# Moving two square roots, one weight copy, one conditioning step and the top-key rounds in a two-layer hybrid trunk

## The chip, the cores and the metric

The kernel runs on one core of a Trainium2 chip. The metric is the device time of one execution in microseconds (us); lower is better. The engines each run their own instruction stream in order and meet only at semaphores: TensorE (PE: matmuls and transposes), ScalarE (ACT), VectorE (DVE), GpSimd (POOL, here mostly an issuer of DMAs) and SyncE (SP, which issues the weight DMAs).

## The reference, cut to what matters

Two layers, 256 tokens, width 1024. Each layer makes one projection of the normalised input and cuts it by columns for three token mixers:

```
cq, ckv, kr, qkv_b, qkv_c, iq, ik, iw, gate_logits = split_columns(h @ w_in)
A: q_a  = rms_norm(cq, g_cq) @ w_uq;  kv_a = rms_norm(ckv, g_ckv) @ w_ukv   # then 8 heads, rope, softmax
B: 4 heads, head-wise rms_norm of q and k, linear distance bias
C: score = sum_h relu(iq_h . ik) * iw_h                                     # 16 index heads
   idx   = top_k(score, 64)           # a query sees only these keys; 4 heads
merged = sum_i sigmoid(g_i) * y_i;  x = x + gate1 * (merged @ w_out)
x = x + gate2 * SwiGLU(...)
```

The shift, scale and gate vectors come from `silu(c) @ W_ada + b_ada`, a product that the kernel does on VectorE, one 1 MB tile at a time.

## The kernel before, in words

**Weights.** All weight matrices are cut into slabs of 128 x 2048 words (some are narrower), 73 per layer, which SP loads in order into a ring of three buffers `raw`. For each slab `s`, `hi(l, s)` (L1001, ScalarE) writes the rounded copy `w_hi`, and `lo(l, s)` (L1371, VectorE) the remainder `w_lo = raw - w_hi`; TensorE then makes three passes (hi x hi, hi x lo, lo x hi). TensorE can't begin a slab before its `lo`. Activations are split in the same way. Where such a copy stands in the ScalarE and VectorE programs is written out by hand, and so is everything else's order.

**The stage after the input projection.** TensorE's order is: gate slab 0; transposes of cq and ckv; gate slab 1; the three slabs of w_uq (`token_slab(S_UQ + j)`, L611 to L613), each followed by `index_scores(j)` (L748, L751: eight small matmuls, four heads at a time, into banks 4 to 7); the slab of w_ukv (`S_UKV`) into banks 0 to 3; `index_scores(3)`; gate slab 2 into bank 0 (L542 to L544); transposes for branches C and B; gate slabs 3 to 5; transposes of the A heads' queries (kind 0), gate slab 6, transposes of the A heads' keys (kind 1), and half of gate slab 7. These waits matter here:
- `index_scores(0)` waits until `gate_act(1)` has emptied bank 6 (`gate_out` 2).
- `index_scores(j)` waits for all of `index_relu(j - 1)` (`relu_done`), as it writes the same four banks.
- each chunk of w_ukv waits for the copy of the q result out of its bank (`uq_out`, L1197), which is scaled by the reciprocal rms of cq and so waits for `cq_rstd`.
- gate slab 2 waits for the first copy of the kv result (`ukv_out`, L1209).

**ScalarE's order there** (L1154 to L1215): squares and sums of cq and ckv (L1153); the rounded copy `y_hi` (L1158); `gate_act(0)` (a tanh, L1056); `hi(S_UQ + 1)`; `pair_squares(0)` (L1164); `gate_act(1)` (tanh); `hi(S_UQ + 2)`; a wait for `pair_sums(0)`; `pair_squares(1)`; `index_relu(0)` (L1179); `hi(S_UKV)`; the two square roots of the cq and ckv sums (L1186); `index_relu(1)`; the two square roots of the pair sums (L1191), each behind its `pair_sums`; `uq_out` (L1197); `hi(S_GATE1)`; `index_relu(2)`; squares of q (L1204); `hi(S_GATE1 + 1)`; `ukv_out` (L1209).

**VectorE's order there**: `pair_sums(0)` (L1546); `lo(S_UQ + 2)`; `index_sum(0)` (L1560, L1563); seven small operations on the rotary key (L1575 to L1582); `pair_sums(1)`; the reciprocal of the cq and ckv roots (L1586); `lo(S_UKV)`; `index_sum(1)`; `pair_norm(0)` (L1593 to L1595); `lo(S_GATE1)`; in layer 0 `ada_next()`, one tile of the conditioning product (two operations of L1378); `index_sum(2)`, and so on. The DMA of such a tile is issued by POOL, far ahead.

**Top keys.** `top_keys(t, rounds)` (L1615 and L1616) finds eight largest scores of every query per round and strikes them out: 8 rounds for tokens 0 to 127 (t = 0, 128 keys wide) and 8 for tokens 128 to 255 (t = 1, 256 wide). They are spread: five rounds of t = 0 stand between the copies of the turned queries (kind 0, L1664) and `lo(S_GATE1 + 7)`, then come the copies of the turned keys (kind 1, L1662).

**The heads.** 16 heads (4 of B, 8 of A, 4 of C) go through a software pipeline with step n. On VectorE a step is `scores_max(n)` (L1682), `normalize(n - 1)` (L1688, L1690), at odd n from 5 a `y_lo`, at n = 5, 10, 14 and 20 a `lo`, and then one piece of the top keys: two rounds of t = 0 at n = 0, one at n = 1, one round of t = 1 at each of n = 2 to 9, and at n = 10 two operations that make the mask `sel_nd` of branch C (L1714, L1715), which heads 12 to 15 need. On TensorE a step is `scores(n + 1)` (L808, L809), which waits for `scores_max(n - 1)` since it writes the same bank; `turn_p(n - 2)` (L818); `weigh_v(n - 3)` (L834); and at n = 1, 3, 5, 8, ... half a gate slab. ScalarE has the exponentials (L1251).

Of the kernel before, what the change touches and what calls it, by code (L numbers as in the profile page):

```python
# [10 lines left out]
ACT = mybir.ActivationFunctionType  # L11
# [13 lines left out]
Q_RANK, KV_RANK = 768, 256  # L25
# [33 lines left out]
S_GATE1 = S_UKV + 1  # L59
# [89 lines left out]
def slab_words(s):  # L149

    if S_B <= s < S_GATE0:
        return PB
    return 2 * Q_RANK if S_UQ <= s < S_UKV else SLAB


def gate_slab_no(g):

    return S_GATE0 + g if g < 2 else S_GATE1 + g - 2


def gate_bank(g):

    return 7 - g if g < 2 else (g + 1) % 3 if g < 6 else g - 5 if g < 8 else g % 2
# [43 lines left out]
def build(nc, x, c, ada, slabs, vec, gain_rows, const, out):  # L207
    with ExitStack() as ctx:
# [3 lines left out]
        def event(name, per_layer):  # L212
            return Event(ctx.enter_context(nc.semaphore(name)), per_layer)
# [26 lines left out]
        eps = small[:, 0:1]  # L240
        ssc = small[:, 1:5]
# [58 lines left out]
        def gate(g):  # L300
            if g < 6:
                at = [C_IQ, 1024, C_C][g // 2]
                return proj[:, g % 2, at:at + 512]
            return own[:, (g - 6) * 512:(g - 5) * 512]
# [58 lines left out]
        cq_ss = event("cq_ss", 4)  # L363
        cq_std = event("cq_std", 2)
        cq_rstd = event("cq_rstd", 1)
# [619 lines left out]
        def _(act):  # L985
# [8 lines left out]
            def hi(l, s):  # L994

                n, w = l * NS + s, slab_words(s)
                act.wait_ge(raw_in[n % RING].sem, 16 * (n // RING + 1))
                if n >= RING:

                    act.wait_ge(slab_used.sem, n - RING + 1)  # L1000
                nc.scalar.activation(w_hi[:, n % RING, 0:w], raw[:, n % RING, 0:w], ACT.Copy).then_inc(hi_ready.sem, 1)  # L1001
# [50 lines left out]
            def gate_act(l, g):  # L1052

                s = gate_slab_no(g)
                act.wait_ge(slab_used.sem, slab_used.at(l, s + 1))
                nc.scalar.activation(gate(g), bank[gate_bank(g)][:, :], ACT.Tanh, scale=0.5).then_inc(gate_out.sem, 1)  # L1056
# [17 lines left out]
            for l in range(DEPTH):  # L1074
                if l == 0:
# [28 lines left out]
                    for k in range(KT):  # L1104
# [6 lines left out]
                        if k >= 4:  # L1111
                            act.wait_ge(first_lo.sem, k - 3)
                        nc.scalar.activation(first_h[k % 4], first_xt[k], ACT.Identity, bias=mod[:, 0, SH1 + k:SH1 + k + 1],
                                             scale=coef[:, 0, k:k + 1]).then_inc(first_hs.sem, 1)
# [42 lines left out]
                for k in range(KT):  # L1157
                    nc.scalar.activation(y_hi[:, k, :], bank[k // 2][:, (k % 2) * T:(k % 2 + 1) * T], ACT.Copy,  # L1158
                                         scale=cols[:, l, R_GQ + k:R_GQ + k + 1]).then_inc(cq_hi.sem, 1)
# [3 lines left out]
                def pair_squares(kind, base):  # L1163
                    nc.scalar.activation(acc[:, 0:1024].rearrange("p (t n) -> p t n", t=TT),  # L1164
                                         proj[:, :, base:base + 512], ACT.Square).then_inc(psq_done.sem, 1)

                pair_squares(0, C_C)
                gate_act(l, 1)
                hi(l, S_UQ + 2)
                act.wait_ge(pss_done.sem, pss_done.at(l, 1))  # L1170
# [2 lines left out]
                def index_relu(j):  # L1173
                    for h in range(4 * j, 4 * j + 4):
                        act.wait_ge(idx_sc.sem, idx_sc.at(l, h + 1))
                        if h >= 4:

                            act.wait_ge(idx_acc.sem, idx_acc.at(l, 2 * (h - 3)))
                        nc.scalar.activation(relu_b[h % 4], bank[4 + h % 4][:, 0:P + T], ACT.Relu)\  # L1179
                            .then_inc(relu_done.sem, 1)  # L1180

                index_relu(0)
                hi(l, S_UKV)
                act.wait_ge(cq_ss.sem, cq_ss.at(l, 4))
                for m, n in ((0, Q_RANK), (1, KV_RANK)):
                    nc.scalar.activation(ssc[:, 2 * m:2 * m + 2], ssc[:, 2 * m:2 * m + 2], ACT.Sqrt, bias=eps,  # L1186
                                         scale=1.0 / n).then_inc(cq_std.sem, 1)
                index_relu(1)
                for kind, ss in ((0, ss16), (1, ss16b)):
                    act.wait_ge(pss_done.sem, pss_done.at(l, kind + 1))  # L1190
                    nc.scalar.activation(ss, ss, ACT.Sqrt, bias=eps, scale=1.0 / HD).then_inc(pstd_done.sem, 1)  # L1191
                act.wait_ge(cq_rstd.sem, cq_rstd.at(l, 1))
                act.wait_ge(slab_used.sem, slab_used.at(l, S_UQ + 3))
                for t in range(TT):
                    for ch in range(2):
                        at = t * Q_RANK + 384 * ch
                        nc.scalar.activation(q_a[:, at:at + 384], bank[2 * t + ch][:, 0:384], ACT.Copy,  # L1197
                                             scale=ssc[:, t:t + 1]).then_inc(uq_out.sem, 1)
                hi(l, S_GATE1)
                index_relu(2)  # L1200
                act.wait_ge(uq_out.sem, uq_out.at(l, 4))

# [35 lines left out]
                for kind in range(2):  # L1238
                    act.wait_ge(mla_tp.sem, mla_tp.at(l, kind + 1))
                    for b in range(2):  # L1240
                        m = A_HEADS * kind + 2 * b
# [115 lines left out]
        def _(dve):  # L1357
# [9 lines left out]
            def lo(l, s):  # L1367

                n, w = l * NS + s, slab_words(s)
                dve.wait_ge(hi_ready.sem, n + 1)  # L1370
                nc.vector.tensor_tensor(w_lo[:, n % RING, 0:w], raw[:, n % RING, 0:w], w_hi[:, n % RING, 0:w],  # L1371
                                        ALU.subtract).then_inc(lo_ready.sem, 1)
# [20 lines left out]
            def ada_next(count=1):  # L1393
                for _ in range(count):
                    ada_half(0)
                    ada_half(1)
# [85 lines left out]
            for l in range(DEPTH):  # L1482
# [61 lines left out]
                def pair_sums(kind, ss):  # L1544
                    dve.wait_ge(psq_done.sem, psq_done.at(l, kind + 1))
                    nc.vector.tensor_reduce(ss, acc[:, 0:1024].rearrange("p (m d) -> p m d", d=HD), AX_X, ALU.add)\  # L1546
                        .then_inc(pss_done.sem, 1)

                pair_sums(0, ss16)
                lo(l, S_UQ + 2)  # L1550

                def index_sum(j):
# [28 lines left out]
                link(nc.vector.tensor_tensor(krw[:, :, half:], kr[:, :, 0:half], sin[:, :, half:], ALU.mult))  # L1581
                link(nc.vector.tensor_tensor(krr, krr, krw, ALU.add))  # L1582
                dve.sem_inc(kr_done.sem, 1)
                pair_sums(1, ss16b)
                dve.wait_ge(cq_std.sem, cq_std.at(l, 2))
                nc.vector.reciprocal(ssc, ssc).then_inc(cq_rstd.sem, 1)  # L1586
                lo(l, S_UKV)

                def pair_norm(kind, base, ss, fac):
# [8 lines left out]
                index_sum(1)  # L1598
                pair_norm(0, C_C, ss16, K_FAC + 16)
                lo(l, S_GATE1)  # L1600
                if l == 0:
                    ada_next()
                index_sum(2)
                pair_norm(1, C_B, ss16b, K_FAC)
                lo(l, S_GATE1 + 1)
# [5 lines left out]
                def top_keys(t, rounds):  # L1611

                    v = score[:, 0:P] if t == 0 else score[:, P:P + T]
                    for _ in range(rounds):
                        link(nc.vector.max(top8, v))  # L1615
                        link(nc.vector.match_replace(v, top8, v, TAKEN))  # L1616
# [39 lines left out]
                for kind in range(2):  # L1656
                    dve.wait_ge(mla_tp.sem, mla_tp.at(l, kind + 1))
                    for b in range(2, 4):
                        m = A_HEADS * kind + 2 * b
                        dst = qk_t[0:A_QK, m:m + 2, :].rearrange("p a t -> p (a t)")  # L1660
                        if kind:
                            ins = nc.vector.tensor_copy(dst, bank[4 + b][0:A_QK, :])  # L1662
                        else:
                            ins = nc.vector.tensor_scalar(dst, bank[4 + b][0:A_QK, :], fold[0:A_QK, l, 0:1], None,  # L1664
                                                          ALU.mult)
                        ins.then_inc(mla_out_d.sem, 1)
                    if kind == 0:
                        top_keys(0, 5)
                        lo(l, S_GATE1 + 7)

                def scores_max(n):
                    kind, h = HEADS[n]
# [21 lines left out]
                for n in range(NH + 5):  # L1694
                    if n < NH:
                        scores_max(n)
                    if 1 <= n <= NH:
                        normalize(n - 1)
                    if 5 <= n < NH + 4 and n % 2:
                        pair = (n - 5) // 2  # L1700
                        dve.wait_ge(y_hi_done.sem, y_hi_done.at(l, pair + 1))
                        nc.vector.tensor_tensor(y_lo[:, PAIR_Y[pair], :], bank[2 + pair % 2][:, 0:T],
                                                y_hi[:, PAIR_Y[pair], :], ALU.subtract).then_inc(y_lo_done.sem, 1)
                    if n - 2 in GATE_AT:

                        lo(l, gate_slab_no(GATE_AT[n - 2]) + 2)

                    if n < 2:
                        top_keys(0, 2 - n)
                    elif n < 10:  # L1710
                        top_keys(1, 1)
                    if n == 10:

                        link(nc.vector.tensor_scalar(score[:], score[:], TAKEN / 2, NEG, ALU.is_ge, ALU.mult))  # L1714
                        link(nc.vector.tensor_tensor(sel_nd[:], score[:], neg_dist, ALU.add))  # L1715
                    if l == 0 and n in (15, 17):
                        ada_next()
# [181 lines left out]
```

## Time and profile before

| | us |
|---|---|
| median of 3 runs (lowest to highest) | 921.4 (919.91 to 922.18) |
| the profiled execution: its own time | 919.91 |
| its span | 917.7 |
| TensorE busy | 888.4 |
| VectorE busy | 679.2 |
| ScalarE busy | 498.7 |

The span is the time from the first to the last instruction of the profiled execution. Busy time is the time in which an engine has an instruction in work; matmuls overlap, and their ends are modelled. Where a row ends in square brackets, the engine sat idle before it for so many us, and the arrow says what it waited for.

### The profile page before, as it was taken

The page shows a single profiled execution, that of the slowest core. Times are in us where ns is not written, and L with a number is a line of the kernel's source. Part 1 is how long each engine was busy: PE and PEld are TensorE (multiplying, and loading weights), DVE is VectorE, ACT ScalarE, POOL GpSimd, SP SyncE. Part 2 cuts the span into 40 slices and gives each one's busy share as a digit, 9 for nine tenths or more (in the row PEclk, how much of TensorE's full clock was granted, in tenths as well). Part 3 has the DMA queues.
Part 4 walks back from the last instruction along what each step waited for, and adds up shares of the span by engine and source line. Part 5 has one row for each costly group of instructions (what it writes and reads, how often), then busy time and mean ns, then how long its engine had stood idle before and what let it go on. Part 6 is the DMA issues. An engine that isn't in the chain of part 4 may idle for free.

```text
span 917.7 us, 12715 instructions
## 1 busy us (share of the span) xinstructions
PE 888.4 (97%) x5012; PEld 760.7 (83%) x5012; DVE 679.2 (74%) x1065; ACT 498.7 (54%) x724; POOL 28.8 (3%) x52
## 2 busy tenths in 40 slices
PE   8999999998999999999989999999999999999998
PEld 5888989977977888888868998897798788888886
DVE  6987999787797675774779968986759865674544
ACT  6555886546457433443473468955644753433531
POOL 1010000000000000000001000000000000000000
PEclk9999999999999999999999999999999999999999
DMA  9979835243644777686529974451173466454441
GB/s 374 423 305 374 320 112 220 82 151 139 258 187 146 280 268 269 247 312 267 215 106 365 358 253 153 156 213 46 47 291 122 184 227 230 148 220 184 149 172 46
DMA packets 29580, 197.72 MB, mean 215 GB/s; under 512 B 3537, under 2 KB 3793, under 8 KB 7506
## 3 DMA queue, kind: packets, MB, share of 16 engines
q1 hardware_dynamic: 23474, 154.83, 45.3%
q0 software_dynamic: 5760, 41.95, 12.0%
q8 instruction: 40, 0.66, 0.3%
q10 hardware_dynamic: 288, 0.15, 0.1%
q14 instruction: 18, 0.15, 0.0%
HBM read 195.86 MB, written 1.05 MB: 215 GB/s over the span
## 4 chain that ended last, share of the span: by engine, by line
PE 68%; DVE 18%; ACT 7%; issue 3%; DMA 3%; DVEq 0%; ACTq 0%
PE bank L581 14%; PE bank L583 13%; PE bank L582 13%; DVE w_lo L1371 7%; PE bank L542 6%; PE bank L543 6%; PE bank L544 6%; DMA raw<-in_slabs_dram 3%; ACT w_hi L1001 2%; DVE front L1378 2%; PE bank L936 1%; DVE acc L1682 1%; DVE x_t L1423 1%; PE bank L709 1%; PE bank L708 1%
## 5 line engine op out<-in xcount | busy, mean ns | idle before, releaser
L1371 DVE TENSOR_TENSOR w_lo<-raw,w_hi 128x2048 fp32r<-128x2048 f32 (+2 forms) x146 | 316.8, 2172 | 130.9 <-ACT w_hi L1001 129.3
L1001 ACT ACTIVATE w_hi<-raw 128x2048 fp32r<-128x2048 f32 (+2 forms) x146 | 264.3, 1811 | 153.9 <-PE bank L583 92.6
L581 PE MATMUL bank<-w_hi,h_hi 128*128 128x512 f32 x536 | 211.2, 394 | 7.5 <-DVE w_lo L1371 5.1
L583 PE MATMUL bank<-w_lo,h_hi 128*128 128x512 f32 x536 | 209.2, 390 | 0.0
L582 PE MATMUL bank<-w_hi,h_lo 128*128 128x512 f32 x536 | 208.9, 390 | 0.0
L581 PEld LDWEIGHTS bank<-w_hi,h_hi 128*128 128x128 f32 x536 | 100.6, 188 | 33.7 <-DVE w_lo L1371 7.0
L583 PEld LDWEIGHTS bank<-w_lo,h_hi 128*128 128x128 f32 x536 | 100.6, 188 | 21.4
L582 PEld LDWEIGHTS bank<-w_hi,h_lo 128*128 128x128 f32 x536 | 100.7, 188 | 20.2
L542 PE MATMUL bank<-h_hi,w_hi 128*128 128x256 f32 x384 | 112.4, 293 | 4.6 <-ACT proj L1209 3.4
L543 PE MATMUL bank<-h_lo,w_hi 128*128 128x256 f32 x384 | 109.3, 285 | 0.0
L544 PE MATMUL bank<-h_hi,w_lo 128*128 128x256 f32 x384 | 109.2, 284 | 0.0
L1378 DVE CUSTOM_DVE_ANT_0 front<-front,cond,cols 128x1024 f32<-128x1024 f32 x68 | 85.3, 1290 | 3.1 <-DMA front<-in_ada_dram 3.1
L542 PEld LDWEIGHTS bank<-h_hi,w_hi 128*128 128x128 f32 x384 | 74.1, 193 | 8.2 <-ACT proj L1209 4.2
L543 PEld LDWEIGHTS bank<-h_lo,w_hi 128*128 128x128 f32 x384 | 74.2, 193 | 0.1
L544 PEld LDWEIGHTS bank<-h_hi,w_lo 128*128 128x128 f32 x384 | 74.2, 193 | 0.0
L581 PE MATMUL bank<-w_hi,y_hi 128*128 128x512 f32 x176 | 71.3, 405 | 0.0
L582 PE MATMUL bank<-w_hi,y_lo 128*128 128x512 f32 x176 | 69.5, 395 | 0.0
L583 PE MATMUL bank<-w_lo,y_hi 128*128 128x512 f32 x176 | 69.4, 394 | 0.0
L1315 ACT ACTIVATE proj<-bank 128x256 f32<-128x256 f32 x44 | 16.9, 384 | 76.3 <-PE bank L583 76.2
L1251 ACT ACTIVATE acc<-acc,small 128x128 f32<-128x128 f32 x64 | 28.6, 450 | 36.3 <-DVE small L1682 36.3
L583 PEld LDWEIGHTS bank<-w_lo,y_hi 128*128 128x128 f32 x176 | 33.2, 189 | 7.8
L582 PEld LDWEIGHTS bank<-w_hi,y_lo 128*128 128x128 f32 x176 | 33.3, 189 | 6.8
(201 smaller groups left out, 1287.5 us busy)
## 6 DMA issues: line engine op xcount, KB each, us to landing
raw<-in_slabs_dram SPq DMA_DIRECT2D x124, 1024.0 KB, 4.9
front<-in_ada_dram POOLq DMA_DIRECT2D x29, 1024.0 KB, 6.1
acc<-in_ada_dram POOLq DMA_DIRECT2D x11, 1024.0 KB, 8.0
raw<-in_slabs_dram SPq DMA_DIRECT2D x16, 552.0 KB, 7.5
front<-in_ada_dram SPq DMA_DIRECT2D x5, 1024.0 KB, 12.1
raw<-in_slabs_dram SPq DMA_DIRECT2D x6, 768.0 KB, 7.6
proj<-in_ada_dram SPq DMA_DIRECT2D x2, 1024.0 KB, 12.7
x_t<-in_x_dram SPq DMA_DIRECT2D x2, 512.0 KB, 4.6
```

Source lines behind the costliest of these rows:

```text
L542: nc.tensor.matmul(b_out, st_hi, mv_hi, start=start, stop=False, skip_group_check=True)
L543: nc.tensor.matmul(b_out, st_hi, mv_lo, start=False, stop=False, skip_group_check=True)
L544: return nc.tensor.matmul(b_out, st_lo, mv_hi, start=False, stop=stop, skip_group_check=True)
L581: nc.tensor.matmul(o, hh, wh, start=first, stop=False)
L582: nc.tensor.matmul(o, hl, wh, start=False, stop=False)
L583: return nc.tensor.matmul(o, hh, wl, start=False, stop=final)
L708: nc.tensor.matmul(o, hh, wh, start=(k == 0), stop=False)
L1001: nc.scalar.activation(w_hi[:, n % RING, 0:w], raw[:, n % RING, 0:w], ACT.Copy).then_inc(hi_ready.sem, 1)
L1251: nc.scalar.activation(p_sb[n % 4][:, c0:c1], p_sb[n % 4][:, c0:c1], ACT.Exp, bias=negmax[n % 2][:, t:t + 1], scale=-1.0, accum_out=rowsum ...
L1315: nc.scalar.activation(silu_g[n % 2], bank[4 + t][:, 0:256], ACT.Silu).then_inc(silu_done.sem, 1)
L1371: nc.vector.tensor_tensor(w_lo[:, n % RING, 0:w], raw[:, n % RING, 0:w], w_hi[:, n % RING, 0:w], ALU.subtract).then_inc(lo_ready.sem, 1)
L1378: ins = nc.vector.tensor_tensor_reduce(w, w, cond[:], 1.0, cols[:, l, col:col + 1], ALU.mult, ALU.add, mod[:, l, col:col + 1])
```

## The change: what it does

Four edits, each in both layers unless it says otherwise:
1. The two square roots of the cq and ckv sums (ScalarE) move from behind `hi(S_UKV)` to between `pair_squares(0)` and `gate_act(1)`; the reciprocal that they feed (VectorE) moves from behind `pair_sums(1)` to behind `pair_sums(0)`.
2. The two square roots of the pair sums move ahead of `index_relu(1)`, and `hi(S_GATE1)` moves from behind the four `uq_out` copies to ahead of them.
3. In layer 0 one `ada_next()` moves from behind `lo(S_GATE1)` to ahead of `pair_sums(1)`.
4. The top keys: the five rounds of t = 0 are no longer between the two kinds; all eight stand after the loop over kinds, ahead of `scores_max(0)`. The eight rounds of t = 1 stand in steps 0 to 7 instead of 2 to 9, and the mask is made at step 8 instead of 10.

```diff
                 pair_squares(0, C_C)
+                act.wait_ge(cq_ss.sem, cq_ss.at(l, 4))
+                for m, n in ((0, Q_RANK), (1, KV_RANK)):
+                    nc.scalar.activation(ssc[:, 2 * m:2 * m + 2], ssc[:, 2 * m:2 * m + 2], ACT.Sqrt, bias=eps,
+                                         scale=1.0 / n).then_inc(cq_std.sem, 1)
                 gate_act(l, 1)
                 hi(l, S_UQ + 2)
...
                 index_relu(0)
                 hi(l, S_UKV)
-                act.wait_ge(cq_ss.sem, cq_ss.at(l, 4))
-                for m, n in ((0, Q_RANK), (1, KV_RANK)):
-                    nc.scalar.activation(ssc[:, 2 * m:2 * m + 2], ssc[:, 2 * m:2 * m + 2], ACT.Sqrt, bias=eps,
-                                         scale=1.0 / n).then_inc(cq_std.sem, 1)
-                index_relu(1)
                 for kind, ss in ((0, ss16), (1, ss16b)):
                     act.wait_ge(pss_done.sem, pss_done.at(l, kind + 1))
                     nc.scalar.activation(ss, ss, ACT.Sqrt, bias=eps, scale=1.0 / HD).then_inc(pstd_done.sem, 1)
+                index_relu(1)
+                hi(l, S_GATE1)
+
                 act.wait_ge(cq_rstd.sem, cq_rstd.at(l, 1))
                 act.wait_ge(slab_used.sem, slab_used.at(l, S_UQ + 3))
...
-                hi(l, S_GATE1)
                 index_relu(2)
...
                 pair_sums(0, ss16)
+                dve.wait_ge(cq_std.sem, cq_std.at(l, 2))
+                nc.vector.reciprocal(ssc, ssc).then_inc(cq_rstd.sem, 1)
                 lo(l, S_UQ + 2)
...
                 dve.sem_inc(kr_done.sem, 1)
+                if l == 0:
+                    ada_next()
                 pair_sums(1, ss16b)
-                dve.wait_ge(cq_std.sem, cq_std.at(l, 2))
-                nc.vector.reciprocal(ssc, ssc).then_inc(cq_rstd.sem, 1)
                 lo(l, S_UKV)
...
                 lo(l, S_GATE1)
-                if l == 0:
-                    ada_next()
                 index_sum(2)
...
                     if kind == 0:
-                        top_keys(0, 5)
                         lo(l, S_GATE1 + 7)
+                top_keys(0, 8)
...
-                    if n < 2:
-                        top_keys(0, 2 - n)
-                    elif n < 10:
+                    if n < 8:
                         top_keys(1, 1)
-                    if n == 10:
+                    if n == 8:
```

## Rows read from the trace of the kernel before

**Rows 1.** The page's first lines: span; then busy us, share of the span and instructions of each engine.
```profile
span 917.7 us, 12715 instructions
PE 888.4 (97%) x5012; PEld 760.7 (83%) x5012; DVE 679.2 (74%) x1065; ACT 498.7 (54%) x724; POOL 28.8 (3%) x52
```
**Rows 2.** TensorE's waits: line, what it waited for; total us, times, longest.
```profile
PE bank L542 <- ACT proj L1209: 3.4, 2, 1.7
PE bank L808 <- DVE small L1682: 3.1, 4, 1.1
```
**Rows 3.** Timeline of TensorE, layer 0: start, duration (us), instruction, count.
```profile
106.45 0.50 PE L748 MATMUL bank<-row,front 32*128 32x128 f32 x8
...
117.94 0.47 PE L611 MATMUL bank<-w_hi,y_hi 128*128 128x512 f32 x1
...
123.69 0.50 PE L748 MATMUL bank<-row,front 32*128 32x128 f32 x8
...
126.34 0.42 PE L542 MATMUL bank<-h_hi,w_hi 128*128 128x256 f32 x1 [1.71 <-ACT proj L1209]
...
129.97 0.28 PE L544 MATMUL bank<-h_hi,w_lo 128*128 128x256 f32 x1
```
**Rows 4.** Stretches of 1 us: busy PE, PEld, DVE, ACT, POOL; PEclk; DMA share, GB/s.
```profile
127.00:128.00 1.00, 1.00 (x6) 1.00 (x6) 1.00 (x3) 1.00 (x2) 0.00 (x0) 0.50 0.98 418
577.00:578.00 1.00, 0.72 (x6) 0.72 (x7) 0.90 (x3) 1.00 (x3) 0.00 (x0) 1.00 1.09 459
```
**Rows 5.** Timeline of ScalarE, layer 0.
```profile
103.49 0.59 ACT L1056 ACTIVATE proj<-bank 128x512 f32<-128x512 f32 x1
...
112.41 1.28 ACT L1186 ACT_TABLE_LOAD   x1
...
114.09 1.61 ACT L1179 ACTIVATE acc<-bank 128x384 f32<-128x384 f32 x4
...
117.22 2.00 ACT L1197 ACTIVATE front<-bank,small 128x384 f32<-128x384 f32 x4 [1.12 <-PE bank L613]
119.09 1.93 ACT L1001 ACTIVATE w_hi<-raw 128x2048 fp32r<-128x2048 f32 x1
...
125.55 2.48 ACT L1209 ACTIVATE proj<-bank,small 128x512 f32<-128x512 f32 x4
```
**Rows 6.** Timeline of VectorE, layer 0.
```profile
104.35 1.28 DVE L1378 CUSTOM_DVE_ANT_0 front<-front,cond,cols 128x1024 f32<-128x1024 f32 x1
...
106.76 1.22 DVE L1546 TENSOR_REDUCE small<-acc 128x16 f32<-128x1024 f32 x1
...
112.59 0.22 DVE L1575 TENSOR_TENSOR rstd<-proj 128x64 f32<-128x64 f32 x1
...
114.19 1.22 DVE L1546 TENSOR_REDUCE small<-acc 128x16 f32<-128x1024 f32 x1
...
115.41 2.26 DVE L1371 TENSOR_TENSOR w_lo<-raw,w_hi 128x2048 fp32r<-128x2048 f32 x1
```
**Rows 7.** Timeline of ScalarE, layer 1: `pair_squares(0)`.
```profile
554.02 1.05 ACT L1164 ACTIVATE acc<-proj 128x1024 f32<-128x1024 f32 x1
```
**Rows 8.** Timeline of TensorE, layer 1: `index_scores(0)` and gate slab 2.
```profile
557.39 0.50 PE L748 MATMUL bank<-row,front 32*128 32x128 f32 x8
...
577.28 0.39 PE L542 MATMUL bank<-h_hi,w_hi 128*128 128x256 f32 x1 [1.71 <-ACT proj L1209]
```
**Rows 9.** Timeline of VectorE, layer 1, from the turned queries to the first head.
```profile
608.32 0.28 DVE L1615 MAX8 small<-score 128x8 f32<-128x128 f32 x1
...
612.35 2.29 DVE L1371 TENSOR_TENSOR w_lo<-raw,w_hi 128x2048 fp32r<-128x2048 f32 x1 [0.50 <-ACT w_hi L1001]
...
615.76 0.28 DVE L1682 CUSTOM_DVE_ANT_0 acc<-bank,konst 128x128 f32<-128x128 f32 x1
```
**Rows 10.** Timeline of TensorE, layer 1: `scores(2)` and `scores(13)`.
```profile
618.45 0.38 PE L808 MATMUL bank<-kz_t,front 128*128 128x128 f32 x2
...
654.36 0.49 PE L808 MATMUL bank<-kz_t,front 128*128 128x128 f32 x2 [0.48 <-DVE small L1682]
```

## The prediction

> **What bounds the kernel now.** I read the page first, then TensorE's waits, then the timelines of the three engines around the edits. TensorE is busy for 888.4 of a span of 917.7 us [rows 1], so only 29.3 us of idle time can be won at all, and whatever makes TensorE wait longer is paid in full. One wait lies inside the changed stage: 3.4 us in two pieces, for the kv copies [rows 2]. In layer 0 `index_scores(3)` starts at 123.69, TensorE then idles 1.71 us, and gate slab 2 starts at 126.34 [rows 3]. So eight small matmuls take 126.34 - 1.71 - 123.69 = 0.94 us. From there the clock is at half: the granted clock is 0.50 of full (1.2 instead of 2.4 GHz) [rows 4]. The 17 matmuls from 126.34 to 129.97 take 3.63 us [rows 3]; at 0.12 us each (a gate slab's spacing at full clock) they would take 2.04, so one fall costs 1.6. The same 1.71 us in layer 1 [rows 8] is followed by full clock [rows 4]. The question is therefore not how much work ScalarE and VectorE save (none), but whether each edit makes TensorE's next release earlier or later.
>
> **Edit 1, the early roots.** The roots stand between the end of a table load, 112.41 + 1.28, and the relus at 114.09, so they take 0.38 us plus a gap of 0.02 [rows 5]. Before, they stood between relus and copies, with tanh used on both sides only far away: one load, shared with the pair roots. Now they stand between two tanh calls, so a load comes ahead of them, another ahead of `gate_act(1)`, and a third ahead of the pair roots: two more loads per layer. In layer 0 `gate_act(1)` starts at 103.49 [rows 5]; now at 103.49 + 1.28 + 0.38 + 1.28 + 0.05 of gaps = 106.5, ending at 107.1. `index_scores(0)` waits for it and started at 106.45 [rows 3]; it now starts at 107.15: +0.7. In layer 1 `pair_squares(0)` starts at 554.02 and lasts 0.95 before the next instruction [rows 7], so tanh ends at 554.97 + 2.99 + 0.6 = 558.6; `index_scores(0)` stood at 557.39 [rows 8], so +1.2.
>
> This is where a rule speaks against the change. The Trainium skill, "ScalarE: Activation LUTs", section "Table sets: the hidden batching unit", says to group calls by table set; its section on what a load costs prices a switch at about 2.66 us with the drain. The trace shows 1.28 and no drain: the relus come 1.68 us after the load's start, with 0.38 of roots between [rows 5]. By the page's price each layer's first wait would be 2.8 us longer.
>
> **Edits 2 and 3, what now stands ahead of `uq_out`.** The chain runs: `pair_sums(1)` -> pair roots -> `index_relu(1)` -> `index_scores(2)`, and -> `hi(S_GATE1)` -> `uq_out` -> w_ukv.
> Layer 0. ScalarE behind tanh at 107.0: `hi(S_UQ + 2)` 1.4 (a slab three quarters as wide as the 1.93 one [rows 5]), squares 0.95, four relus 1.5, so `hi(S_UKV)` runs from 110.8 to 112.75; load 1.3, first root 0.25: ready at 114.3 and waiting for VectorE. VectorE: `lo(S_UQ + 2)` waits for its `hi` until 108.4 instead of starting at 107.9; so the rotary key starts at 113.2 instead of 112.59 and ends 1.6 later [rows 6]. Now comes the moved `ada_next`, 106.76 - 104.35 = 2.41 us [rows 6]: 117.2. `pair_sums(1)` takes 115.3 - 114.19 = 1.13: 118.35. `lo(S_UKV)` ends at 120.55. ScalarE: second root until 118.65, relus (1.5 [rows 5]) until 120.15, `hi(S_GATE1)` (1.8) until 121.95, first `uq_out` (0.5) at 122.45. TensorE would be through with the third w_uq slab at 117.75 (117.94 - 0.9 for `index_scores(2)`, + 0.7), idles 2.4 us for the relus, does `index_scores(2)` in 0.9, idles 1.4 more for `uq_out`, and starts w_ukv at 122.5 instead of 117.94 [rows 3]. The slab and the gap take 123.69 - 117.94 = 5.75, so it ends at 128.25. From `uq_out` to `ukv_out` ScalarE needs 125.55 - 117.22 - 1.87 (the `hi` that moved away) = 6.5 [rows 5]: first kv copy at 121.95 + 6.5 = 128.5, done 129.1. So the 1.71 us idle vanishes, but gate slab 2 starts at 129.2 instead of 126.34: +2.9. If the clock stays full, the old fall (1.6) is saved: +1.3. With 2.4 + 1.4 us idle around only 0.9 of small matmuls I take one fall, +2.9.
> Layer 1 has no `ada_next`. `lo(S_UQ + 2)` waits for its `hi` until 559.85 and ends at 561.55, `index_sum(0)` at 564.6, rotary key 566.2, `pair_sums(1)` 567.35, root 567.65, relus 569.15, `hi(S_GATE1)` 570.95, `uq_out` 571.45. TensorE ends the third w_uq slab at 569.2, with no wait for relus; `index_scores(2)` ends at 570.1; 1.4 us idle; w_ukv from 571.5 to 577.25; kv copy at 570.95 + 6.5 + 0.6 = 578.1; gate slab 2 at 578.2 against 577.28 [rows 8]: +0.9 (+2.5 with a fall). I take +0.9, as its idle time is less than where one of two fell.
>
> **Edit 4, the top keys.** Before, five rounds of t = 0 stood from 608.32 to 612.35 - 0.50, so one takes 0.706 us. They filled the time until `hi(S_GATE1 + 7)` came, and even so VectorE idled 0.50 for it ahead of the `lo` [rows 9], as that `hi` hangs on gate slab 6. The `lo` can't start earlier, so the time they leave stays empty, and all eight rounds now stand behind the turned keys: `scores_max(0)` starts at 615.76 + 8 x 0.706 = 621.4 instead of 615.76 [rows 9], and ends 0.63 later (by its two instructions), at 622.05. TensorE stands at `scores(2)` from 618.45 [rows 10], so it waits 3.6 us (the cover was 618.45 - 616.39 = 2.1). Behind it VectorE is not short for long: TensorE waits for `scores_max` only four times in both layers, 3.1 us in total [rows 2], and steps 2 to 7 have the same work as before. Steps 0 and 1 have 256-wide rounds instead of three narrow ones, no more in sum, with half a gate slab on TensorE beside them. What comes back: steps 8 to 10 have no rounds and no mask, and the wait of 0.48 at `scores(13)` [rows 10] goes; that is all that TensorE can gain there. Net +3.1 per layer, +6.2 in both. Bounds per layer: 0 if TensorE had other work there (it has none in its order), 5.6 if nothing were covered. After 3.6 us idle, more than twice the wait that was followed by a fall in one of two cases, I take a fall in each layer: +3.2.
> The Trainium skill, "TensorE: Matmul & The Clock Gate", section on HAM oscillation, says that waits between groups of matmuls throw the array back to its slow clock again and again. Taken for every new wait, layer 1's front would fall too, and the sum would be 1.6 higher; the full clock behind 1.71 us of idle time in layer 1 [rows 4, 8] speaks against that.
>
> **Sum.** 2.9 + 0.9 + 6.2 + 3.2 = +13.2 us on the profiled execution's 919.9 (span 917.7 and 2.2 around it): 933.1. That execution is the fastest of the three runs; from their median, 921.4, the same sum gives 934.6. I say 934.
>
> **Rivals.**
> (a) The clock doesn't fall in the new waits. Then 1.3 + 0.9 + 6.2 = +8.4: 928.3 to 929.8. For it: one of two waits of 1.71 us left the clock alone. Against: the new ones are more than twice as long. 20%.
> (b) The front stage pays back, as the earlier `hi` takes ScalarE's idle 1.12 us ahead of `uq_out` [rows 5]: both waits of 1.71 and the fall go (-5.0), heads as above (+9.4): +4.4, 924 to 926. It needs `uq_out` no later than before; the working above has it 4.6 and 2.6 us late. 8%.
> (c) Not slower: the eight rounds fit into VectorE's idle time ahead of `scores_max(0)`. Place: between the `lo` at 612.35 and `scores(2)`. Price: with (b)'s -5.0 and -0.5 per layer, 914 to 915.5. It decides once less than 2.1 us of rounds is left there; 5.6 stand there by order. 4%.
> (d) A table switch costs more than its load once tanh is running. By a drain as long again as the load (1.3, estimated from the row of the load), four more of them in the two fronts and most on TensorE's path: +5, 938 to 940. This is the rule on a load's cost named under edit 1. 5%.
> The forecast itself: 63%, between 931 and 938 (one more fall, or one fewer, is 1.6). The range 927.5 to 938.5 leaves out (b), (c) and part of (d).
> Three runs of this kernel spread over 2.3 us, so 0.3% (2.8 us) is about what can be told. Only (c) gives faster: 4%. Same, if parts of (b) and (c) meet: 3%. Slower: 93%.
>
> **What the changed profile would show.** Seven table loads per layer in place of five around these stages, one right behind `pair_squares(0)`. TensorE waiting at `index_scores(0)` for tanh (0.7, 1.2 us), in layer 0 at `index_scores(2)` for a relu (2.4), at w_ukv for L1197's copy (1.4 twice), no longer at gate slab 2; at `scores(2)` for `scores_max` 3.6 us in both layers, with a granted clock of 0.5 behind it; VectorE idle for some 4 us ahead of the `lo` of gate slab 7. It is wrong if the wait at gate slab 2 simply vanishes, or if `scores(2)` waits under 1 us.

## The result and the profile after

The changed kernel takes 935.95 us (median; 935.54 to 936.70), the kernel before 920.65 in the same comparison (919.47 to 922.18). The ratio is 1.0166 (95% interval 1.0147 to 1.0183): 15.3 us slower. The profiled execution took 935.88 us with a span of 933.7, which is 16.0 more than before.

The page's first lines after the change (the counterpart of [rows 1]):

```profile
span 933.7 us, 12719 instructions
PE 894.6 (96%) x5012; PEld 765.1 (82%) x5012; DVE 680.0 (73%) x1065; ACT 503.3 (54%) x728; POOL 28.2 (3%) x52
```

The work is the same but for four more ScalarE instructions: the table loads, two per layer. TensorE's busy time grew by 6.2 us although it has the same 5012 matmuls; 5.0 of these are matmuls at the slower clock, by the table at the end of this section. Its idle time grew from 29.3 to 39.1 us. TensorE's waits after the change (line, what it waited for: total us, times, longest), against [rows 2]:

```profile
PE bank L808 <- DVE small L1683: 9.4, 4, 3.6
PE bank L611 <- ACT front L1199: 2.8, 2, 1.4
PE bank L748 <- ACT acc L1183: 2.6, 1, 2.6
PE bank L748 <- ACT proj L1056: 1.8, 2, 1.1
```

The 3.4 us at gate slab 2 are gone. In their place stand 7.2 us ahead of it, and the waits for `scores_max` rose from 3.1 to 9.4. The timeline of TensorE in layer 0, against [rows 3]:

```profile
107.37 0.50 PE L748 MATMUL bank<-row,front 32*128 32x128 f32 x8 [0.68 <-ACT proj L1056]
...
120.60 0.50 PE L748 MATMUL bank<-row,front 32*128 32x128 f32 x8 [2.59 <-ACT acc L1183]
...
122.97 0.77 PE L611 MATMUL bank<-w_hi,y_hi 128*128 128x512 f32 x1 [1.35 <-ACT front L1199]
...
131.09 0.50 PE L748 MATMUL bank<-row,front 32*128 32x128 f32 x8
...
131.96 0.39 PE L542 MATMUL bank<-h_hi,w_hi 128*128 128x256 f32 x1
```

The w_ukv slab now takes 131.09 - 122.97 = 8.12 us instead of 5.75: its first matmul lasts 0.77 instead of 0.47. ScalarE in the same stretch shows why it is so late, against [rows 5]:

```profile
103.62 1.28 ACT L1170 ACT_TABLE_LOAD   x1
104.92 0.48 ACT L1170 ACTIVATE small<-small 128x2 f32<-128x2 f32 x2
105.42 1.28 ACT L1056 ACT_TABLE_LOAD   x1
...
112.97 1.28 ACT L1190 ACT_TABLE_LOAD   x1
114.27 0.31 ACT L1190 ACTIVATE small<-small 128x16 f32<-128x16 f32 x1
118.72 0.31 ACT L1190 ACTIVATE small<-small 128x16 f32<-128x16 f32 x1 [4.15 <-DVE small L1547]
118.94 1.61 ACT L1183 ACTIVATE acc<-bank 128x384 f32<-128x384 f32 x4
120.42 1.93 ACT L1001 ACTIVATE w_hi<-raw 128x2048 fp32r<-128x2048 f32 x1
122.22 2.01 ACT L1199 ACTIVATE front<-bank,small 128x384 f32<-128x384 f32 x4
```

A root of 0.31 us waits 4.15 us for `pair_sums(1)`, and the relus that TensorE needs stand behind it in ScalarE's order, then a weight copy, then the copy that frees the bank.

Layer 1, against [rows 8]:

```profile
569.16 0.50 PE L748 MATMUL bank<-row,front 32*128 32x128 f32 x8 [1.08 <-ACT proj L1056]
...
582.30 0.48 PE L611 MATMUL bank<-w_hi,y_hi 128*128 128x512 f32 x1 [1.42 <-ACT front L1199]
...
588.92 0.39 PE L542 MATMUL bank<-h_hi,w_hi 128*128 128x256 f32 x1
```

Ahead of the heads, VectorE in layer 1 idles for the `w_hi` of gate slab 7, where five rounds of top keys had been, against 0.50 us in [rows 9]:

```profile
623.93 2.29 DVE L1372 TENSOR_TENSOR w_lo<-raw,w_hi 128x2048 fp32r<-128x2048 f32 x1 [3.88 <-ACT w_hi L1001]
```

and TensorE waits at `scores(2)` in both layers. Against [rows 10]:

```profile
176.89 0.77 PE L808 MATMUL bank<-kz_t,front 128*128 128x128 f32 x2 [3.60 <-DVE small L1683]
...
215.00 0.49 PE L808 MATMUL bank<-kz_t,front 128*128 128x128 f32 x2
...
633.85 0.77 PE L808 MATMUL bank<-kz_t,front 128*128 128x128 f32 x2 [3.60 <-DVE small L1683]
```

The row at 215.00 is `scores(13)` of layer 0, whose wait of 0.48 has gone, as forecast. Behind the waits in layer 0's front and in the heads of both layers the granted clock is at half (0.50); in layer 1's front, behind 1.42 us of wait, it stays full (the row at 582). Stretches of 1 us (busy PE, PEld, DVE, ACT, POOL; PEclk; DMA share, GB/s):

```profile
124.00:125.00 1.00, 1.00 (x4) 0.81 (x3) 0.93 (x4) 1.00 (x4) 0.00 (x0) 0.50 0.99 418
178.00:179.00 1.00, 1.00 (x6) 0.91 (x5) 0.96 (x6) 0.92 (x4) 0.00 (x0) 0.50 0.00 0
582.00:583.00 1.00, 0.70 (x3) 0.64 (x4) 0.90 (x4) 1.00 (x4) 0.00 (x0) 1.00 0.84 352
635.00:636.00 1.00, 1.00 (x6) 0.91 (x5) 0.96 (x6) 0.93 (x4) 0.00 (x0) 0.50 0.00 0
```

By the starts of the same matmuls in both traces, the 16.0 us of span come together as in the table. "Clock" is what the matmuls behind a wait took longer at half clock, "spacing" is small gaps that have no row of their own, and "given back" is time that is saved from `scores(13)` on:

| stretch | us later | made of |
|---|---|---|
| up to the first w_uq slab, layer 0 | 0.2 | |
| to gate slab 3, layer 0 | 4.0 | waits 0.7 + 2.6 + 1.35 - 1.7; clock +2.4 at w_ukv, -1.5 at gate slab 2 |
| heads, layer 0 | 5.6 | wait 3.6, clock 2.7, spacing 0.1, given back 0.8 |
| to the first w_uq slab, layer 1 | 0.8 | 0.5 of it a wait for w_lo ahead of gate slab 0 |
| to gate slab 3, layer 1 | 1.0 | waits 1.1 + 1.4 - 1.7, 0.2 of spacing |
| heads, layer 1 | 4.4 | wait 3.6, clock 1.4, spacing 0.2, given back 0.8 |

### The profile page after: what moved, and what is told of

It is laid out like the page before. It is cut to its first block, busy times and chain, and to the rows that moved or that the text cites. A ratio compares the mean times of both kernels' runs of the same rounds, so it can differ in the third digit from the quotient of the medians.

```text
span 933.7 us, 12719 instructions
## 1 busy us (share of the span) xinstructions
PE 894.6 (96%) x5012; PEld 765.1 (82%) x5012; DVE 680.0 (73%) x1065; ACT 503.3 (54%) x728; POOL 28.2 (3%) x52
## 3 DMA queue, kind: packets, MB, share of 16 engines
HBM read 195.86 MB, written 1.05 MB: 211 GB/s over the span
## 4 chain that ended last, share of the span: by engine, by line
PE 61%; DVE 21%; ACT 8%; DMA 6%; issue 3%; SPq 0%; DVEq 0%; ACTq 0%
PE bank L581 12%; PE bank L583 12%; PE bank L582 12%; DVE w_lo L1372 9%; PE bank L542 6%; PE bank L544 6%; PE bank L543 6%; DMA raw<-in_slabs_dram 4%; ACT w_hi L1001 3%; DVE front L1379 3%; PE bank L834 1%; PE bank L936 1%; DVE acc L1379 1%; PE bank L809 1%; DVE x_t L1424 1%
```

## The experiments

All times are differences of medians against runs of the kernel before on the same chip.

### The two halves apart

The first run has only edit 4:

```diff
-                        top_keys(0, 5)
                         lo(l, S_GATE1 + 7)
+                top_keys(0, 8)
...
-                    if n < 2:
-                        top_keys(0, 2 - n)
-                    elif n < 10:
+                    if n < 8:
                         top_keys(1, 1)
-                    if n == 10:
+                    if n == 8:
```

> The kernel before with edit 4 alone (top keys and mask). Theory, cover lost: scores(2) waits for scores_max 3.6 us in both layers, each wait is followed by a fall of the clock (1.6 to 3 us), 0.5 to 0.8 per layer comes back at scores(13): +9 to +10.5 us against the kernel before. Rival, the waits are that long only because the front stage has shifted VectorE against TensorE: waits well under 3.6 us, below +6.

Measured: 931.12 against 920.89 us, +10.2; ratio 1.0116 (1.0096 to 1.0136). The rival falls. The wait is 3.60 us in layer 0 and 3.59 in layer 1, with the waits of the front stage as before; the timeline of TensorE in layer 0:

```profile
172.76 0.77 PE L808 MATMUL bank<-kz_t,front 128*128 128x128 f32 x2 [3.60 <-DVE small L1682]
...
177.87 0.38 PE L808 MATMUL bank<-kz_t,front 128*128 128x128 f32 x2
```

From `scores(2)` to `scores(3)` it is 5.1 us here, 6.3 in the changed kernel (176.89 to 183.15) and 3.5 before. So the fall's price is not fixed: 1.6 here, 2.7 there, behind a wait of the same length.

One thing in layer 0's front did differ. Behind the wait of 1.70 us at gate slab 2 the clock stayed full here, and TensorE then waited for VectorE at gate slab 3; a stretch of 1 us, then the timeline of TensorE:

```profile
127.00:128.00 1.00, 1.00 (x10) 1.00 (x10) 1.00 (x3) 1.00 (x2) 0.00 (x0) 1.00 1.04 442
```

```profile
126.35 0.39 PE L542 MATMUL bank<-h_hi,w_hi 128*128 128x256 f32 x1 [1.70 <-ACT proj L1209]
...
135.06 0.36 PE L542 MATMUL bank<-h_hi,w_hi 128*128 128x256 f32 x1 [0.95 <-DVE w_lo L1371]
```

Gate slab 3 starts at 135.06 against 135.35 before: without the fall the kernel before would have gained only 0.3 us there, not 1.6.

The second run has edits 1 to 3 and the top keys as before.

> The kernel before with edits 1 to 3 alone. Theory: layer 0 waits of 0.7 (tanh), 2.6 (relu), 1.35 (uq_out) and a fall at w_ukv, no wait at gate slab 2: +4; layer 1 waits of 1.1 and 1.4, no fall: +1. Sum +5, between +4 and +7 by the clock. With the run of edit 4 alone it should add up to the whole +15. Rival, the stage pays back by itself and suffers only from its neighbour: -5 to 0.

Measured: 924.80 against 920.89 us, +3.9; ratio 1.0041 (1.0026 to 1.0056), 0.1 under the lower end of the range expected. The stage doesn't pay back by itself. The two halves sum to 14.1 us of the 15.3, within their intervals.

### What of the front stage costs

Undoing edit 3 alone in the changed kernel:

```diff
-                if l == 0:
-                    ada_next()
                 pair_sums(1, ss16b)
...
                 lo(l, S_GATE1)
+                if l == 0:
+                    ada_next()
                 index_sum(2)
```

> The changed kernel with edit 3 undone (ada_next of layer 0 back behind lo(S_GATE1)). Theory, the relus of layer 0 stand behind pair_sums(1), which stands behind ada_next: index_scores(2) waits 0.2 instead of 2.6 us, w_ukv still 1.35 us for uq_out, layer 1 unchanged; with the fall gone VectorE's w_lo for gate slab 3 is the next limit: -2.4 to -4 us against the changed kernel, +11.5 to +13 against the kernel before. Rival, the table load and the earlier waits set the relus, and ada_next only fills a hole: 0, that is +15.

Measured: 931.60 against 920.02 us, +11.6; ratio 1.0115 (1.0091 to 1.0139), so some 3.7 us better than the changed kernel. The relu wait is gone from layer 0. Beside the wait for tanh (0.69), two waits are left there in TensorE's timeline, the one for `uq_out` and a new one:

```profile
120.27 0.47 PE L611 MATMUL bank<-w_hi,y_hi 128*128 128x512 f32 x1 [1.42 <-ACT front L1199]
...
135.62 0.36 PE L542 MATMUL bank<-h_hi,w_hi 128*128 128x256 f32 x1 [0.97 <-DVE w_lo L1372]
```

The second is gate slab 3 waiting for VectorE: once TensorE is early enough there, `w_lo` is the limit. Gate slab 3 starts 0.3 us later than in the kernel before (135.35), where the changed kernel was 4.0 late: in this trace one moved pair of operations (2.4 us on VectorE) is worth 3.7 of layer 0's 4.0.

Edit 1 alone on the kernel before:

```diff
                 pair_squares(0, C_C)
+                act.wait_ge(cq_ss.sem, cq_ss.at(l, 4))
+                for m, n in ((0, Q_RANK), (1, KV_RANK)):
+                    nc.scalar.activation(ssc[:, 2 * m:2 * m + 2], ...)
                 gate_act(l, 1)
...
                 hi(l, S_UKV)
-                act.wait_ge(cq_ss.sem, cq_ss.at(l, 4))
-                for m, n in ((0, Q_RANK), (1, KV_RANK)):
-                    nc.scalar.activation(ssc[:, 2 * m:2 * m + 2], ...)
                 index_relu(1)
...
                 pair_sums(0, ss16)
+                dve.wait_ge(cq_std.sem, cq_std.at(l, 2))
+                nc.vector.reciprocal(ssc, ssc).then_inc(cq_rstd.sem, 1)
                 lo(l, S_UQ + 2)
...
                 pair_sums(1, ss16b)
-                dve.wait_ge(cq_std.sem, cq_std.at(l, 2))
-                nc.vector.reciprocal(ssc, ssc).then_inc(cq_rstd.sem, 1)
```

> The kernel before with edit 1 alone. Theory: two more table loads per layer ahead of gate_act(1) and hi(S_UQ + 2), so index_scores(0) waits 0.7 and 1.1 us, and everything behind moves by that, with the wait of 1.7 at gate slab 2 unchanged: +1.5 to +2 us. Rival, the loads cost more than their rows show (a drain as long again): +4 or more. Rival, VectorE's or ScalarE's slack behind it takes it up: 0.

Measured: 922.36 against 920.28 us, +2.1; ratio 1.0019 (1.0008 to 1.0030), that is 0.7 to 2.8 us. The theory's +1.5 to +2 lies in this interval; 0 and the +4 or more that a drain would have cost do not. Its trace has the two waits for tanh, 0.32 us in layer 0 (where the stage began late) and 1.08 in layer 1:

```profile
PE bank L748 <- ACT proj L1056: 1.4, 2, 1.1
```

The Trainium skill ("ScalarE: Activation LUTs", "What ACT_TABLE_LOAD costs") adds a drain to the 1.28 us of a load. In the trace after the change the root starts 104.92 - 103.62 = 1.30 us behind the load's start, and the next load comes at 105.42: no drain is on the path here. The advice of that page's section "Table sets: the hidden batching unit", to group calls by set, is borne out all the same: with both tanh calls on one side of the roots, the next run has no wait for tanh.

The changed kernel with the two roots behind `gate_act(1)`:

```diff
                 pair_squares(0, C_C)
+                gate_act(l, 1)
                 act.wait_ge(cq_ss.sem, cq_ss.at(l, 4))
                 for m, n in ((0, Q_RANK), (1, KV_RANK)):
                     nc.scalar.activation(ssc[:, 2 * m:2 * m + 2], ...)
-                gate_act(l, 1)
```

> The changed kernel with the two cq and ckv roots behind gate_act(1) instead of ahead of it, so that both tanh calls share a table and all roots share one. Theory, two table loads per layer ahead of the tanh are the cause of the waits at index_scores(0) (0.7, 1.1 us) and, in layer 1, of the wait at w_ukv (1.4): layer 0 gains 0.7 to 1, layer 1 about 2.5 as it then has neither its old wait at gate slab 2 nor the new ones: -3 to -4 against the changed kernel, +11 to +12 against the kernel before. Rival, the two loads are hidden and the gain is only what the tanh itself waited: -1.8, +13.5.

Measured: 932.01 against 920.02 us, +12.0; ratio 1.0134 (1.0113 to 1.0156), so 3.3 better than the changed kernel by the medians, though the intervals overlap. The waits for tanh are gone in both layers, but half of the reason given for layer 1 was wrong. TensorE's waits:

```profile
PE bank L611 <- ACT front L1199: 2.7, 2, 1.4
PE bank L748 <- ACT acc L1183: 1.0, 1, 1.0
```

The wait at w_ukv stands in both layers (1.42 and 1.32 us), as `index_relu(1)` is still behind a root that waits for `pair_sums(1)`: that, and not the table loads, holds `uq_out` up in layer 1. ScalarE there:

```profile
577.12 0.31 ACT L1190 ACTIVATE small<-small 128x16 f32<-128x16 f32 x1 [3.12 <-DVE small L1547]
```

### What the early weight copy is worth by itself

The kernel before with one line moved:

```diff
+                hi(l, S_GATE1)
                 act.wait_ge(cq_rstd.sem, cq_rstd.at(l, 1))
...
-                hi(l, S_GATE1)
                 index_relu(2)
```

> The kernel before, with only hi(S_GATE1) moved ahead of the uq_out copies (roots, ada_next and top keys as before). Theory, the move is what could have paid: layer 1 loses its wait of 1.7 us, layer 0 gets 0.5 us of wait at w_ukv, loses 1.7 at gate slab 2 and its fall (1.6): -3 to -4.5 us. Rival, in layer 0 VectorE has no slack (its w_lo for gate slabs 3 and 4 end 0.4 and 0.1 us ahead of TensorE's start), so what layer 0 gains turns into waits for w_lo: -1.7 to -2.3 us, all of it from layer 1.

Measured: 918.22 against 920.89 us, -2.7; ratio 0.9973 (0.9963 to 0.9983). The size lies between the two, with an interval (-1.6 to -3.4) that reaches into both, and the traces speak for the rival. Layer 1 keeps its gain: gate slab 2 starts 0.87 us after `index_scores(3)` with no wait. In layer 0 the same gain turns into a wait for VectorE at gate slab 3:

```profile
132.02 2.14 PE L772 MATMUL bank<-konst,proj 128*128 128x128 f32 x16 [0.41 <-ACT acc L1179]
...
135.36 0.36 PE L542 MATMUL bank<-h_hi,w_hi 128*128 128x256 f32 x1 [1.20 <-DVE w_lo L1371]
```

Gate slab 3 starts at 135.36, against 135.35 before, although gate slab 2 had started 0.74 us earlier and ran at full clock. In this execution the whole stage began 1.05 us late (a conditioning tile had landed late on VectorE), so the row alone is not the full proof; the kernel with this move and the 5 + 3 rounds, below, began 0.15 us earlier than the kernel before and shows the same wait of 1.20 with gate slab 3 at 134.81. So of the 3.3 us that layer 0 seemed to offer (wait and fall) some 0.4 can be had (135.35 - 134.81 - 0.15); the rest VectorE keeps. The run with edit 4 alone fits: without the fall it gained 0.3.

### Does the clock fall cost what was said

Seven matmuls of the kind that keep TensorE busy at the start, into a bank that nobody reads, put into the wait of the changed kernel (the trace has two records for each, x14):

```diff
                 for n in range(NH + 3):
+                    if n == 1:
+                        for _ in range(7):
+                            nc.tensor.matmul(bank[3][:, 0:T], kz_t[:, 0, 0:P], kz_t[:, 0, :], start=True, stop=True)
                     if 1 <= n < NH - 1:
                         scores(n + 1)
```

> The changed kernel with seven idle-time matmuls (128x256, f32, into a bank that nobody reads) ahead of scores(2), some 3.3 us at full clock, inside the wait of 3.6 us. Theory, clock: scores(2) starts at the same time, but no fall follows: -4.4 us against the changed kernel (2.8 in layer 0, 1.6 in layer 1), so about +11 against the kernel before. Rival, the steps after the wait are slow as VectorE has fallen behind: no gain, +15 or more.

Measured: 931.77 against 920.89 us, +10.9; ratio 1.0120 (1.0099 to 1.0140), 4.4 less than the changed kernel's +15.3, as the theory had it. `scores(2)` of layer 0 starts no earlier than VectorE allows, but what follows is at full clock. Timeline of TensorE, then a stretch of 1 us:

```profile
172.91 3.18 PE L849 MATMUL bank<-kz_t 128*128 128x256 f32 x14
...
176.59 0.49 PE L808 MATMUL bank<-kz_t,front 128*128 128x128 f32 x2 [0.50 <-DVE small L1686]
```

```profile
178.00:179.00 1.00, 1.00 (x10) 1.00 (x10) 0.96 (x6) 0.93 (x5) 0.00 (x0) 1.00 0.00 0
```

From `scores(2)` to `scores(3)` it is 3.6 us again (6.3 in the changed kernel). VectorE had not fallen behind, so the rival falls.

### Can the pieces be had without their price

The kernel before with five rounds left in VectorE's hole and three behind the loop:

```diff
                     if kind == 0:
                         top_keys(0, 5)
                         lo(l, S_GATE1 + 7)
+                top_keys(0, 3)
...
-                    if n < 2:
-                        top_keys(0, 2 - n)
-                    elif n < 10:
+                    if n < 8:
                         top_keys(1, 1)
-                    if n == 10:
+                    if n == 8:
```

> The kernel before with five rounds of t = 0 where they were, three behind the loop over kinds, the eight rounds of t = 1 at steps 0 to 7 and the mask at step 8. Theory: three rounds (2.1 us) fit in the cover of 2.1 us ahead of scores(2), and the 0.5 us wait at scores(13) goes in both layers: -1 to -1.6 us. Rival, the cover is just too short and a wait of some 0.3 us comes at scores(2): 0 to -0.5.

Measured: 919.30 against 920.02 us, -0.7; ratio 0.9988 (0.9975 to 1.0002), which includes no change. In the trace TensorE waits for `scores_max` twice and not four times: the wait at `scores(13)` is gone, as the theory had it.

```profile
PE bank L808 <- DVE small L1683: 2.2, 2, 1.1
```

But the rival's small delay is there too, too short for a row of its own. `scores(2)` starts 3.77 us after `scores(1)`, where it was 3.53, and `scores(3)` 3.60 later instead of 3.52:

```profile
166.93 0.38 PE L808 MATMUL bank<-kz_t,front 128*128 128x128 f32 x2
...
170.70 0.46 PE L808 MATMUL bank<-kz_t,front 128*128 128x128 f32 x2
...
174.30 0.38 PE L808 MATMUL bank<-kz_t,front 128*128 128x128 f32 x2
```

VectorE ends `scores_max(0)` at 170.55, just ahead of `scores(2)`: three rounds fill the cover to the brim. Of the 0.8 us given back in each layer 0.3 is lost here, which leaves 0.5 per layer, 0.9 in both by the starts in the trace: between the theory's 1 to 1.6 and the rival's 0 to 0.5.

With `hi(S_GATE1)` moved as well:

> The kernel before with hi(S_GATE1) moved alone (measured -2.7 us) and the top keys as in the run before this one. Theory: the two stages are apart by gate slabs 3 to 7, so the gains add: -3.7 to -4.3 us. Rival, layer 0's front leaves TensorE bound by VectorE's w_lo, and the second gain is eaten: -3.

Measured: 916.57 against 920.02 us, -3.5; ratio 0.9960 (0.9945 to 0.9975). That is what two gains of -2.7 and -0.7 give if they add (-3.4). It lies between the -3.7 of the theory and the -3 of the rival, and the interval (-2.3 to -5.1) holds both. This is the fastest of the kernels that ran.

Last, the changed kernel with all four causes taken out: the roots ahead of tanh, the relus behind the pair roots, `ada_next` ahead of `pair_sums(1)`, and the five rounds taken out of VectorE's hole:

```diff
                 pair_squares(0, C_C)
+                gate_act(l, 1)
                 act.wait_ge(cq_ss.sem, cq_ss.at(l, 4))
...
-                gate_act(l, 1)
...
+                index_relu(1)
                 for kind, ss in ((0, ss16), (1, ss16b)):
...
-                index_relu(1)
                 hi(l, S_GATE1)
...
                     if kind == 0:
+                        top_keys(0, 5)
                         lo(l, S_GATE1 + 7)
-                top_keys(0, 8)
+                top_keys(0, 3)
```

(and `ada_next` back as above).

> The changed kernel with each of the four found causes taken out and the rest left: the cq and ckv roots behind gate_act(1), index_relu(1) ahead of the pair roots, ada_next back, and five of the eight rounds of t = 0 back where VectorE waits for w_hi. hi(S_GATE1) stays early, the mask at step 8. Theory, these four are the whole loss and what remains is worth what it is worth on the kernel before (measured -3.5 to -4 us with the roots unmoved): -3.5 to -4.5 us against the kernel before. Rival, the early roots still delay hi(S_UQ + 2) by a table load, and with it w_ukv: 0 to -2.

Measured: 917.81 against 920.28 us, -2.5; ratio 0.9966 (0.9956 to 0.9977), which is -3.1 by the ratio (-2.1 to -4.0). The median falls short of the theory's -3.5 to -4.5, though the interval reaches into it, and goes beyond the rival's 0 to -2. Together the four causes cover the loss of 15.3 us. The relus behind the pair roots were taken out only here, with the other three, so their share by itself was not run. The missing fraction of a microsecond against the run before can't be pinned to the early roots: in this trace 1.25 us are a wait for a late weight DMA ahead of gate slab 0 of layer 1, of the kind described at the end.

## Why the prediction was right, and where its sizes were off

Forecast 934, with the result at 935.95 within the likeliest case's own range; +13.2 forecast, +15.3 measured. The mechanism held at every wait that was named; the sizes of the clock falls did not, and one term was missing. Point by point:

- **Edit 1.** Forecast +0.7 and +1.2 at `index_scores(0)`; the trace has 0.68 and 1.08. The load's own 1.28 us was the right price.
- **Edits 2 and 3, the waits.** Forecast in layer 0: 2.4 for the relus, 1.4 for `uq_out`, none at gate slab 2; the trace: 2.59, 1.35, none. Layer 1: forecast 1.4 and +0.9 in all; the trace 1.42 and +1.0. The run with `ada_next` back shows the cause in layer 0. That layer 1's +0.9 came without a fall was partly luck: in the run with `ada_next` back the same wait of 1.42 us was followed by half clock, and the w_ukv slab took 7.3 us instead of 5.8.
- **The clock in layer 0's front is the first mis-sized term.** It said that one fall goes and one comes, 1.6 each. One did each, but the new one cost 2.4 at w_ukv, and what was saved at gate slab 2 was 1.5. With that and 0.2 us more of waits and spacing, layer 0 came to 4.0 instead of 2.9.
- **Edit 4.** Forecast a wait of 3.6 us in both layers and 0.5 back; the trace 3.60 twice and 0.8 back, as with the wait of `scores(13)` (0.5) went some 0.25 us of spacing in the same step.
- **The fall behind it is the second mis-sized term.** 1.6 each was taken; the changed kernel's trace has 2.7 in layer 0 and 1.4 in layer 1. The filled wait shows that this is the clock and not a VectorE that has fallen behind.
- **A term that was missing.** 0.8 us between the heads of layer 0 and the w_uq slabs of layer 1, 0.5 of it a wait for a weight slab whose DMA landed late. Nothing was moved there, but whether the edits have a part in it is open (see the last section).
- **A rival that was thought out too simply.** Case (b), where the front pays back, counted layer 0's 1.7 us of wait and 1.6 of clock as gain. The runs with the early weight copy show that some 0.4 of these 3.3 can be had: VectorE's w_lo for gate slab 3 is nearly as late. Most of the gain of that move is layer 1's.

The differences are 1.1 (front, layer 0), 0.1 (front, layer 1), 0.9 (heads of layer 0: 5.6 instead of 4.7) and 1.0 (the missing term, with 0.2 ahead of the stage in layer 0), less 0.3 (heads of layer 1: 4.4 instead of 4.7): 2.8 us, which is what lies between the forecast's 13.2 and the 16.0 of the two spans.

## What to carry to other kernels

When an instruction moves in an in-order engine's program, read what stands behind it and not only what it feeds: a root of 0.3 us that waits for another engine held eight matmuls, a bank and a weight slab. Work that fills an engine's wait is free only in that hole; moved behind it, it is paid in full less the cover at the new place (5.6 us of rounds against 2.1 of cover gave 3.6 of wait). Before counting a stall as gain, look which other engine is just in time behind it.

## What the runs showed of the hardware

**The price of a clock fall varies.** Behind the same wait of 3.60 us, TensorE needed from 4.9 (layer 1 of the changed kernel, 633.85 to 638.79) to 6.3 us (layer 0 of the changed kernel and of the run with `ada_next` back) from `scores(2)` to `scores(3)`, against 3.5 at full clock. A fall so cost 1.4 to 2.8 us. Even within the trace of edit 4 alone it is 5.1 in one layer and 6.0 in the other. A wait of 1.4 us at w_ukv in layer 1 was followed by full clock in the changed kernel; in the trace with `ada_next` back, behind the same wait of 1.42 us, it was at half:

```profile
580.00:581.00 1.00, 1.00 (x3) 0.76 (x3) 1.00 (x2) 1.00 (x4) 0.00 (x0) 0.50 0.16 66
```

The Trainium skill ("TensorE: Matmul & The Clock Gate", "HAM oscillation — how this bites in real kernels") tells of waits that throw the array back to the slow clock over and over; here waits of 3.6 us did so in each of the eight cases in four traces, and waits of 1.4 to 1.7 us only in some.

**Weight DMAs land at varying times, and TensorE feels it where a w_lo is just in time.** ScalarE's longest wait for a slab ahead of gate slab 0 of layer 1 was 2.19 us in the kernel before, 4.01 in the changed kernel and 4.87 in the mended one, with the same order of DMAs:

```profile
545.98 1.92 ACT L1001 ACTIVATE w_hi<-raw 128x2048 fp32r<-128x2048 f32 x1 [4.01 <-DMA raw<-in_slabs_dram]
```

TensorE then waited 0, 0.51 and 1.25 us. The loads were not issued late: from SyncE's issue to ScalarE's start it was 4.8 us before (529.38 to 534.16), 6.7 in the changed kernel (539.27 to 545.98) and 7.9 in the mended one (528.53 to 536.47). TensorE's wait there shows in four of the twelve traces (0.5 to 1.5 us). All four have the early roots, as have three that don't show it, so the runs don't tell whether the edits have a part in it.

The same happens ahead of layer 0's stage. VectorE waited for a conditioning tile 0.42 us in the kernel before and 2.81 in the kernel with the 5 + 3 rounds, which began its first w_uq slab 2.2 us later. So an absolute start in one trace says little; the distances within a stage are what is compared here. What makes the landing vary was not tried.
